# Mixture-of-experts loop: each weight first for the 16 slots, then for the 64

### Which function is being tuned?

```python
gate = jnp.minimum(xb @ w_gate[e] + b_gate[e], SWIGLU_LIMIT)
up = jnp.clip(xb @ w_up[e] + b_up[e], -SWIGLU_LIMIT, SWIGLU_LIMIT)
glu = gate * jax.nn.sigmoid(SWIGLU_ALPHA * gate)
return ((up + 1.0) * glu) @ w_down[e] + b_down[e]
```

### Which lines change?

The two loops of `weight_use` change places: the side slots go through the whole weight first, with the waits for the halves, then comes `between`, then the main slots, whose last matmul on a half now raises `unit_done`. In `bias`, `start` and `stop` change sides accordingly: for the gate weight it is now the side bank that has been accumulated ahead of the bias.

```diff
                 for m, start in which:
                     mm(bank[BANK_OF[m]][:], ones_main[32 * m:32 * m + 6, :], bias_main[32 * m:32 * m + 6, q, :],
-                       start=start, stop=not start)
-                for m, _ in which:
+                       start=True, stop=False)
+                for m, start in which:
                     mm(bank[BANK_OF[m] + 1][:, 0:QUARTER], ones_side[32 * m:32 * m + 12, :],
-                       bias_side[32 * m:32 * m + 12, q, :], start=True, stop=False)
+                       bias_side[32 * m:32 * m + 12, q, :], start=start, stop=not start)
...
                     pe.wait_ge(weights_in[u], landed * 16)
                     for k in range(KU):
                         n = (u - u0) * KU + k
-                        for h in range(2):
-                            mm(main[MAIN * h:MAIN * (h + 1), :], cols[:, n, 0:MAIN],
-                               unit_tile(u)[:, k, h * PAIR:(h + 1) * PAIR], start=bool(ahead_of_bias) and n == 0,
+                        for j in range(4):
+                            mm(side[32 * j:32 * j + 32, 0:QUARTER], cols[:, n, MAIN:PAD],
+                               unit_tile(u)[:, k, j * QUARTER:(j + 1) * QUARTER], start=bool(ahead_of_bias) and n == 0,
                                stop=n == KC - 1 and not ahead_of_bias)
                 if between:
                     between()
                 for u in (u0, u0 + 1):
                     for k in range(KU):
                         n = (u - u0) * KU + k
-                        for j in range(4):
-                            i = mm(side[32 * j:32 * j + 32, 0:QUARTER], cols[:, n, MAIN:PAD],
-                                   unit_tile(u)[:, k, j * QUARTER:(j + 1) * QUARTER], start=False, stop=n == KC - 1)
+                        for h in range(2):
+                            i = mm(main[MAIN * h:MAIN * (h + 1), :], cols[:, n, 0:MAIN],
+                                   unit_tile(u)[:, k, h * PAIR:(h + 1) * PAIR], start=False, stop=n == KC - 1)
                     i.then_inc(unit_done, 1)
```

### What did one profiled run look like?

One profiled execution on the slowest core, in us unless ns is written; L12 is line 12 of the kernel. 1 busy time (PEld: TensorE's weight loads), 2 busy tenths in 40 slices (PEclk: granted clock), 3 DMA queues, 4 the chain that ended last, 5 costly groups with the idle time before them and its releaser, 6 DMA issues.

```text
span 1343.9 us, 26217 instructions
## 1 busy us (share of the span) xinstructions
PE 1280.9 (95%) x11083; PEld 573.2 (43%) x11083; DVE 274.6 (20%) x807; ACT 189.3 (14%) x411; POOL 160.3 (12%) x193
## 2 busy tenths in 40 slices
PE   6999959999999999999999999999999999999993
PEld 5774433444444444444444443444343343434431
DVE  6265261111111111111111111111111111111111
ACT  6052111010101010101010101010010101010102
POOL 2100000111111111111111111101011111111110
PEclk9999978999999999999999999999999999999996
DMA  8112538999999999999999999999999999999984
GB/s 262 60 64 90 194 127 306 388 387 387 386 386 386 388 386 387 388 389 389 388 388 389 390 389 390 386 386 386 384 378 386 386 383 379 388 386 383 388 321 139
DMA packets 129633, 454.98 MB, mean 339 GB/s; under 512 B 8503, under 2 KB 16056, under 8 KB 129614
## 3 DMA queue, kind: packets, MB, share of 16 engines
q1 hardware_dynamic: 117006, 430.60, 82.8%
q0 software_dynamic: 12608, 24.12, 8.1%
HBM read 434.83 MB, written 19.87 MB: 338 GB/s over the span
## 4 chain that ended last, share of the span: by engine, by line
PE 76%; DMA 18%; DVE 2%; SPq 2%; ACT 1%; issue 1%; POOLq 0%; POOL 0%; DVEq 0%; ACTq 0%
PE bank L1232 39%; PE bank L1241 20%; DMA ring<-in_w_gate 17%; PE bank L1152 4%; PE bank L996 4%; PE bank L1064 2%; PE bank L1016 2%; SPq L353 1%; PE bank L1023 1%; PE bank L1213 1%; PE bank L1196 1%; PE bank L1089 0%; DVE ring L718 0%; PE bank L1100 0%; DMA sums<-y_both,to_row 0%
## 5 line engine op out<-in xcount | busy, mean ns | idle before, releaser
L1232 PE MATMUL bank<-ring,x_cols 128*64 128x512 f32 x2080 | 464.4, 598 | 9.4 <-DMA ring<-in_w_gate 9.4
L1232 PEld LDWEIGHTS bank<-ring,x_cols 128*64 128x64 f32 x2080 | 143.2, 137 | 289.9 <-issue 268.1
L1241 PE MATMUL bank<-ring,x_cols 128*32 128x256 f32 x4160 | 237.9, 380 | 0.0
L1232 PE MATMUL bank<-ring,act_cols 128*64 128x512 f32 x1024 | 226.8, 595 | 0.0
L1241 PEld LDWEIGHTS bank<-ring,x_cols 128*32 128x32 f32 x4160 | 128.5, 110 | 89.8 <-issue 11.0
L517 POOL TENSOR_TENSOR pace<-steps 1x1 f32<-1x1 f32 x67 | 13.9, 208 | 1098.7 <-ACT y_both L666 793.4
L921 DVE TENSOR_REDUCE token_f<-bank 128x2 f32<-128x4 f32 x34 | 5.5, 163 | 668.6 <-PE bank L1196 668.6
L1232 PEld LDWEIGHTS bank<-ring,act_cols 128*64 128x64 f32 x1024 | 70.7, 137 | 141.1 <-issue 139.8
L1241 PE MATMUL bank<-ring,act_cols 128*32 128x256 f32 x2048 | 117.1, 380 | 0.0
L658 ACT ACTIVATE act_cols<-bank 128x512 f32<-128x512 f32 x32 | 19.1, 597 | 519.3 <-PE bank L996 519.3
L1241 PEld LDWEIGHTS bank<-ring,act_cols 128*32 128x32 f32 x2048 | 63.3, 110 | 64.4 <-issue 26.0
(11 more groups left out here) (200 smaller groups left out, 707.0 us busy)
## 6 DMA issues: line engine op xcount, KB each, us to landing
ring<-in_w_gate SPq DMA_DIRECT2D x66, 2048.0 KB, 19.5
ring<-in_w_up SPq DMA_DIRECT2D x64, 2048.0 KB, 17.1
ring<-in_w_down SPq DMA_DIRECT2D x64, 2048.0 KB, 25.3
ring<-in_w_in SPq DMA_DIRECT2D x2, 2048.0 KB, 17.1
ring<-in_w_out SPq DMA_DIRECT2D x2, 2048.0 KB, 8.3
bias_use<-bias_rows SPq DMA_DIRECT2D x196, 6.0 KB
hx<-in_x SPq DMA_DIRECT2D x4, 512.0 KB, 4.2
sums<-hx SPq DMA_DIRECT2D x4, 512.0 KB, 3.2
```

Source lines behind the costliest of these rows:

```text
L1232: mm(main[MAIN * h:MAIN * (h + 1), :], cols[:, n, 0:MAIN], unit_tile(u)[:, k, h * PAIR:(h + 1) * PAIR], start=bool(ahead_of_bias) and n == ...
L1241: i = mm(side[32 * j:32 * j + 32, 0:QUARTER], cols[:, n, MAIN:PAD], unit_tile(u)[:, k, j * QUARTER:(j + 1) * QUARTER], start=False, stop=n ...
```

### How long did it take before?

| what | value |
|---|---|
| time, median of 3 | 1345.52 us (1344.31 to 1346.47) |
| time of the profiled execution | 1345.61 us |
| its span | 1343.9 us |
| TensorE busy with matmuls | 1280.9 us, 95% |
| TensorE's weight loads (overlap the matmuls) | 573.2 us, 43% |
| VectorE, ScalarE, GpSimd busy | 274.6, 189.3, 160.3 us |
| moved by DMA | 454.98 MB, mean 339 GB/s |
| idle of TensorE that a gate load ended, main-slot matmuls | 9.4 us |

### What did the forecast say?

The prediction took the full DMA to bound the kernel, with TensorE's work hidden in it. A release 1.7 us earlier paid for a need 1.7 us earlier, sum 0: 1345.5 us, 8 times in 10 between 1342.8 and 1348.6.

### Did it help?

About level: a run takes 0.23% more time than it did.

The changed kernel takes 1348.82 us (median of 13 runs, 1346.8 to 1350.6) against 1345.52 us before: ratio 1.0023, 95% interval 1.0015 to 1.0031, so 2.0 to 4.2 us slower. The profiled execution took 1348.96 us, span 1347.2 us (before: 1345.61 and 1343.9).

The account below looks back on a forecast made before the run.

Parts of the forecast that it names:

- The DMA sets the end, and TensorE's work hides in it: Expert loop: DMA full at 388 GB/s, share 1.03; late waits go through a gate weight's load, 25.92 us; TensorE pass 34.05 us.
- Half 1 is needed 1.7 us sooner, and 1.7 us more work is left behind its last landing: Gate use: half 1 first read after 1.8 us instead of 3.5; 1.8 + 1.2 + 7.1 us remain instead of 3.5 + 1.2 + 3.7.
- The earlier release of half 0 starts the stream of loads some 1.7 us sooner: First passes: DMA has room (368 GB/s, share 0.97); half 0, given back about 1.7 us sooner, starts loads that much earlier.
- Every landing keeps that lead, as the DMA never runs dry afterwards: Weight loads through the loop: the 1.7 us lead of the first passes stays in every landing and pays for the earlier need.
- What runs between the two groups comes 3.4 us sooner, and VectorE is ready, so it costs nothing: Between the gate use's groups: VectorE has the needed activation ready 2.4 us into the use, ahead of 3.7 us; no cost counted.
- the sum of the other terms: Gate halves in the loop: landings 1.7 us sooner against 1.7 us more work left behind them, sum 0.
- The rival that was forecast for slower: Loads gain no lead, half 1 is waited for 1.7 us longer, early seams cost tenths: 1349 us; slower by over 0.2%: 0.20.

### Why was the prediction wrong?

The main cause: the change also lets the finding of a later expert's rows (eight small matmuls between the two groups of a weight's product) run 3.4 us sooner. GpSimd issues the DMA gather of those rows sooner with it, and that transfer takes DMA time ahead of the half of a gate weight that TensorE waits for. With that gather alone held back by one wait on GpSimd and all else as changed, the kernel took 1345.03 us against 1346.11 us of the kernel before beside it (ratio 0.9993, 0.9983 to 1.0004); the change as made has the ratio 1.0023 (1.0015 to 1.0031). The early gather thus costs about 0.30%, 4.0 us. With the finding itself put back late the ratio was 0.9988.

Step by step, each step of the prediction in short (a pass is one expert; each weight comes in two halves; landings are of the second half of a gate weight, counted from the loop's start, in one trace each):

- The DMA sets the end, and TensorE's work hides in it. Right. The pass on TensorE stayed at 34.05 us. TensorE waited for gate halves for 11.7 us in all after and 9.4 before, all of it from pass 16 on but for 0.9 us in the first pass after.
- Half 1 is needed 1.7 us sooner, and 1.7 us more work is left behind its last landing. Right in the trace: 19.1 us before, 20.8 after. With this wait alone added to the old order the same 20.8 us stand there, though the times then moved by only 0.6 us (0.9 less to 1.9 more).
- The earlier release of half 0 starts the stream of loads some 1.7 us sooner. Right. The hole in which the DMA's share was 0.61 for 4 us of the first pass is gone (share 1.03), and the landing of pass 2 came 2.4 us sooner. With the release put back to its old time the changed kernel took another 1.9 us (ratio 1.0037 against 1.0023, with overlapping intervals).
- Every landing keeps that lead, as the DMA never runs dry afterwards. This step failed. The lead was 2.4 us in pass 2, 1.5 in pass 3 and 0.2 in pass 6, and the last gate half landed 0.2 us later than before. The DMA did stay full (a share of 0.96 or more in every 3 us of the second pass). Two things are to be told apart. From pass 3 to pass 6 the kernel before caught up by 1.3 us, at 34.4 us a pass against 34.8. It did the same against the kernel with the gather held back (a lead of 2.1 us in pass 3 and 0.9 in pass 6), so this part is not the gather's doing, and no run shows its cause. From there on the gather makes the difference: the passes take 34.90 us with it early, 34.89 in the kernel before and 34.73 with it held back, where the last half lands 4.9 us ahead of the kernel before.
- What runs between the two groups comes 3.4 us sooner, and VectorE is ready, so it costs nothing. This term of zero was the one without a reason. The step asked only whether the inputs would be ready, not what the finding sets off: a gather of 80 rows of 4 KB, 0.33 MB. That is 0.8 us of the DMA at 408 GB/s by its bytes; in the first pass its packets took 1.3 us of all sixteen engines (42.3% of 3.1 us). It was issued at 226.9 us there, the gate half came at 26.3 us after the start instead of the 24.3 of the kernel with the gather held, and TensorE waited 0.92 us.

With the gather held back, the sum of the other terms comes out as forecast in time: 0.9 us under the kernel before, 2.3 less to 0.5 more. By the two single traces it would be 3.2 us from the loop's start to the last matmul, so a landing of one trace is not to be read to the microsecond.

Why the gather can take its share at once: it goes through GpSimd's queue, the weights through SyncE's. It lands 8.0 us after its issue while a gate half lands 19.1 us after its own, so it does not stand in line behind the weights already issued. The Trainium skill, "DMA: Bandwidth & Descriptors", Queues, rings and completion order, says that each DMA engine goes round-robin, packet by packet, between the queues that have work; the landing times agree. The gather now also follows the second scatter-add of the results by 2.6 us (262.1 after 259.5) where it was 6.0 us (263.5 after 257.4), and takes 8.0 us instead of 7.0.

The rival that was forecast for slower said: the loads gain no lead, because the queue was full already, and the end is at 1349 us. The end of the changed kernel's trace looks like it, with no lead left and 1.7 us more work behind the landing. Its reason is not what was measured: the queue had a hole, a lead of 2.4 us was there, and it was lost. That 1349 met the 1348.82 us is in part luck.

What stays open. By the two traces the last landing moved by 5.1 us when the gather was held, and 0.7 us of that stood in pass 6, about the 0.92 us that TensorE waited in the first pass. The other 4.4 us build up in the 26 passes after it, some 0.17 us a pass, with the DMA full in both kernels (387 and 388 GB/s from pass 3 to 14). Each pass moves the same gather in both, so its bytes alone do not explain this. In the changed kernel the gather moves ahead of the awaited half in passes 15 to 32, with the gather held in none; but in the old order with the finding early the same overlap moved the last landing by 0.2 us only, and the time by 1.8 us with zero inside the interval. So the early issue of the gather is shown to be the cause of the lost time, and what inside the DMA makes a pass longer is not shown. Further, 1.45 us of the difference between the two single traces lie ahead of the loop, at a granted clock of 0.83 against 1.00; how much of the medians' 3.3 us is of that kind is not known.

### What carries over to other kernels?

When loads set the pace, a reordered compute stage is costed by every transfer that its semaphores set off, not only by when buffers are needed and given back. Look for the small DMAs on other queues (gathers, scatters, biases): a transfer issued sooner than it is wanted takes its time from the load that is wanted next. A lead in a stream of loads at the start is not yet a lead at the end, even if the stream stays full: here 2.4 us in the second pass were 0.2 us in the sixth. Compare the last landing, and try a small transfer's issue time by itself, as one added wait did here.

### What did the runs show of the hardware?

- Going back and forth between two column groups of 64 and four of 32 cost TensorE 0.29 us for two more changes in a use (10.90 against 10.61 us), and 6 more in a pass of 34.05 us made it 34.9 us and the kernel 1.3% slower.
- A run of eight full-width matmuls put in the middle of a 64-slot group instead of between two groups made the pass 34.21 instead of 34.05 us, and the DMA hid it.
- A gather of 80 rows of 4 KB through GpSimd's queue took 1.3 us of all sixteen DMA engines and landed 7.0 to 8.0 us after its issue, with a stream of 2 MB loads on SyncE's queue whose gate halves took 19.1 us.
- The granted clock of the first 26 us differs from one execution to the next (a mean of 1.00 and 0.83 from 16 to 26 us) and moved the start of the loop by 1.5 us. That is as much as the effects under study, and single traces are best compared from the loop's start.
